# Gated heads: an output product ahead of its norm, a row sum of squares moved behind the next projection

## The chip, the cores and the metric

The kernel runs on one core of one Trainium2 chip. The metric is the device time of one execution in microseconds (us). Three timed runs of the kernel before gave 1868.71, 1867.40 and 1867.53 us: a median of 1867.53 us.

## The reference

One inference step of a one-layer backbone serves 128 context tokens and 512 latent tokens with the same weights: 640 columns of 1024 features, kept transposed (features on the partitions, tokens along the free axis). The layer is a SwiGLU block, a mixer and a second SwiGLU block. The mixer projects its input `h` to four retention heads and eight gated (HGRN2) heads:

```
q = silu(hq) * HG_DK**-0.5;  f = lb + (1-lb)*sigmoid(hf)     # one f per direction
of, ob = gla_scan(q, 1-f, iv, log f, s0)                     # forward, and flipped
o_hg = head_rms(of + flip(ob)) * hg_norm_w * silu(hog)       # head_rms: x * rsqrt(mean(x*x) + EPS)
```

The change lies in the gated heads, around `head_rms` and the gate, and where they hand over to the retention heads.

## The kernel before, in words

Every engine's instructions are written out by hand in program order, and the engines meet at semaphores; nothing plans the order. A weight slab is a tile of 128x1024 that SP loads into one of three slots. It is split into a rounded half `w_hi` (type fp32r) and a remainder `w_lo`, by ScalarE and VectorE (`split_hi_act`, `split_lo_dve`) in the gated heads and by GpSimd (`split_slab`) elsewhere. One projection (`project`) is 8 k tiles of 3 products of 2 halves of 320 columns: 48 matmuls on line 416, each of fp32r operands. It ends in one of two accumulators, `acc[0]` or `acc[1]`, which ScalarE copies out (`hg_evac`, `ret_evac`) before it is written again.

A gated head takes five slabs (two gates, query, output gate, values: `F_, B_, Q_, O_, V_`). `hg_body_pe` puts the pieces of head m between the k tiles of the five projections of head m+1: the transpose of the values (`hg_vt_pe`), eight score products (`hg_unit_pe`, units 0 to 7, line 1908), the key transposes, the state products, the output product (`hg_out_pe`, lines 1935 and 1940), and the row sum of squares (`hg_ss_pe`, line 1946), a product of ones with `o_sq` in plain fp32. Slab 4 (the values) and slab 0 of the head after use the same accumulator.

At the end of a head ScalarE runs sigmoids, a table load and `hg_start_act`'s tail (Ln of the gates, the square, the copy of slab 4, Ln of the keys), then Ln and Exp of the row sum, and waits for `hg_out` (line 1889's product) before it copies the transposed values out to `v_tok` (line 1683), which unit 0 needs, since it writes the same bank. VectorE runs `hg_start_dve`, the gated product (line 1883), the output gate (line 1824), ten scans (line 1829), the two key sums (lines 1833 and 1834), the four arguments of level 0 (lines 1748 to 1751) and the last product (line 1889). GpSimd has nothing to do between the first slabs of the gated heads and the second slabs of the retention heads. Head 0 is started by `hg_start_act(act, 0)` and `hg_sums_dve(dve, 0)`; then a loop runs heads 0 to 6, and head 7 is written out, with the retention's slabs in place of a next head's. The retention starts with `ret_rope_load`, `ret_swap_act` (eight DMAs issued by ScalarE) and `ret_turn_dve`.

Of the kernel before, what the change touches and what calls it, by code (L numbers as in the profile page):

```python
# [28 lines left out]
F32 = mybir.dt.float32  # L29
# [5 lines left out]
P = 128  # L35
# [171 lines left out]
def build(nc, d):  # L207

    ctx = ExitStack()
    with ctx:  # L210
# [77 lines left out]
        masks = sb("hg_masks", [P, LEVELS, P], U32, scope)  # L288
        s_fin, s_dec = sb("hg_sfin", [P, 2, P], F32, scope), sb("hg_sdec", [P, 2, NT], F32, scope)
# [1330 lines left out]
        hg_keyed = sem("hg_keyed")  # L1620
# [24 lines left out]
        def hg_start_act(act, h, squares=None, evac=None):  # L1645

            again = not (isinstance(h, int) and h == 0)
            if again:
                act.preload_act_table_set("sigmoid_and_others")
            else:  # L1650
                act.wait_ge(z_out, Z_SLABS[1])
            gates, keys = ((F_, g_f, 1.0), (B_, g_b, 1.0)), ((F_, k_f, -1.0), (B_, k_b, -1.0), (Q_, q, 1.0))
            order = gates + keys if again else keys + gates
            for src, dst, sc in order + ((O_, out_sig, 1.0),):
                if again and dst is g_f:
                    act.wait_ge(hg_scan, 2 * h)
                if again and dst is k_f:
                    act.wait_ge(hg_arg, N_ARG * h)
                if again and dst is q:
                    act.wait_ge(hg_qk, N_QK * h)  # L1660
                if again and dst is out_sig:
                    act.wait_ge(hg_og, h)
                acc_read(act, "hg", src, h)
                act.activation(dst[:], pre[:, src, :], ACT.Sigmoid, scale=sc).then_inc(hg_sig, 1)
                if not again and dst is k_b:
                    hg_evac(act, 0, V_)
            act.preload_act_table_set("natural_log_exp_and_others")
            for n, (g, after) in enumerate(((g_f, squares), (g_b, evac))):
                act.wait_ge(hg_gate, 2 * h + n + 1)
                act.activation(g[:], g[:], ACT.Ln, bias=lb[:, bass.ds(KT * n + h, 1)]).then_inc(hg_ln, 1)  # L1670
                if after:
                    after()
            act.wait_ge(hg_qk, N_QK * h + 1)
            for k in (k_f, k_b):
                act.activation(k[:], k[:], ACT.Ln).then_inc(hg_ln, 1)

        def hg_act(act, m, h, next_evac, slabs):

            split_hi_act(act, *slabs[0])
# [31 lines left out]
            def squares():  # L1711
# [3 lines left out]
                act.activation(o_sq[:], mix_r[0][:, 0:T], ACT.Square).then_inc(hg_osq, 1)  # L1715

            if h is not None:
                hg_start_act(act, h, squares, lambda: next_evac(4))
            else:
                act.preload_act_table_set("natural_log_exp_and_others")  # L1720
                squares()
                next_evac(4)
# [3 lines left out]
            act.activation(o_rstd[:], o_sq[:], ACT.Exp, scale=-0.5).then_inc(hg_rstd, 1)  # L1726

# [47 lines left out]

        def hg_slabs(h):
# [44 lines left out]
        def hg_sums_dve(dve, h):  # L1821

            dve.wait_ge(hg_sig, 6 * h + 6)
            dve.tensor_tensor(out_gate[:], pre[:, O_, :], out_sig[:], ALU.mult).then_inc(hg_og, 1)
            for n, g in enumerate((g_f, g_b)):
# [4 lines left out]
                last.then_inc(hg_scan, 1)  # L1830
            dve.wait_ge(hg_scan, 2 * h + 2)
# [7 lines left out]
        def hg_dve(dve, m, h, slabs):  # L1839
# [26 lines left out]
            for n in range(3):  # L1866
                for w in range(2):
# [7 lines left out]
                    last.then_inc(hg_state, 1)  # L1875
            if h is not None:
                hg_start_dve(dve, h)

            dve.wait_ge(hg_o, m + 1)
            dve.wait_ge(hg_osq, m + 1)  # L1880
            dve.wait_ge(hg_og, m + 1)
            dve.wait_ge(hg_out, m + 1)
            dve.scalar_tensor_tensor(out=o_gated[:], in0=mix_r[0][:, 0:T], scalar=small["hg_w"][:, bass.ds(m, 1)],
                                     in1=out_gate[:], op0=ALU.mult, op1=ALU.mult).then_inc(mixed[0], 1)
            dve.wait_ge(mixed[0], Uses.hg[0] + HG0 * (m + 1))
            if h is not None:
                hg_sums_dve(dve, h)
# [61 lines left out]
        def hg_body_pe(pe, m, name, i):  # L1949
# [4 lines left out]
            next_head(0)  # L1954
# [504 lines left out]
        def _(pe):  # L2459
# [15 lines left out]
            with pe.Fori(1, HG_HEADS) as h:  # L2475
                hg_body_pe(pe, h - 1, "hg", h)

            hg_body_pe(pe, HG_HEADS - 1, "ret", 0)
            project(pe, "ret", 5, 0, h_hi, h_lo)
# [48 lines left out]
        def _(act):  # L2528
# [20 lines left out]
            act.dma_start(masks[:].rearrange("p u t -> p (u t)"), d["masks"]).then_inc(masks_in, 16)  # L2549
            hg_start_act(act, 0)  # L2550
            act.wait_ge(hi_done, ST.index("hg", 2, 1))
            with act.Fori(1, HG_HEADS) as h:
# [186 lines left out]
```

## Time and profile before

| | us |
|---|---|
| median of 3 runs | 1867.53 |
| profiled execution | 1865.07 |
| its span in the trace | 1863.2 |
| PE busy | 1828.7 |
| DVE busy | 1352.5 |
| ACT busy | 727.9 |
| POOL busy | 392.3 |

The span runs from the first to the last instruction of the trace; 1.87 us of the profiled execution lie outside it. PE is TensorE, DVE VectorE, ACT ScalarE, POOL GpSimd, SP the engine that issues the loads. The gated heads take the stretch from about 523 to 941 us, the retention heads the stretch after it up to about 1150 us. In a timeline row the first number is the start, the second the length in us; in brackets stands how long the engine had been idle and what released it.

### The profile page before, as it was taken

The page shows a single profiled execution, that of the slowest core. Times are in us where ns is not written, and L with a number is a line of the kernel's source. Part 1 is how long each engine was busy: PE and PEld are TensorE (multiplying, and loading weights), DVE is VectorE, ACT ScalarE, POOL GpSimd, SP SyncE. Part 2 cuts the span into 40 slices and gives each one's busy share as a digit, 9 for nine tenths or more (in the row PEclk, how much of TensorE's full clock was granted, in tenths as well). Part 3 has the DMA queues.
Part 4 walks back from the last instruction along what each step waited for, and adds up shares of the span by engine and source line. Part 5 has one row for each costly group of instructions (what it writes and reads, how often), then busy time and mean ns, then how long its engine had stood idle before and what let it go on. Part 6 is the DMA issues. An engine that isn't in the chain of part 4 may idle for free.

```text
span 1863.2 us, 32237 instructions
## 1 busy us (share of the span) xinstructions
PE 1828.7 (98%) x12574; PEld 1797.2 (96%) x12574; DVE 1352.5 (73%) x2118; ACT 727.9 (39%) x1113; POOL 392.3 (21%) x206
## 2 busy tenths in 40 slices
PE   5999999999999999999999999999999999999997
PEld 1999999999999999999999999999999999999997
DVE  5778899985798888888856555644658778826855
ACT  4224433442376666666642224000135144403432
POOL 0450010005200000000035433555551600050010
PEclk9999999999999999999999999999999999999999
DMA  8333225121221111112152221333312422221312
GB/s 317 115 130 130 77 98 211 69 103 56 81 70 62 39 62 56 54 62 70 41 155 89 100 82 63 125 125 137 124 69 68 159 102 91 80 91 58 125 46 68
DMA packets 50455, 179.73 MB, mean 96 GB/s; under 512 B 6960, under 2 KB 11696, under 8 KB 45872
## 3 DMA queue, kind: packets, MB, share of 16 engines
q1 hardware_dynamic: 43776, 168.88, 25.8%
q10 hardware_dynamic: 6576, 9.43, 1.7%
q8 instruction: 71, 1.16, 0.3%
q14 instruction: 32, 0.26, 0.0%
HBM read 170.94 MB, written 4.72 MB: 94 GB/s over the span
## 4 chain that ended last, share of the span: by engine, by line
PE 91%; DVE 3%; ACT 3%; issue 1%; DMA 1%; ACTq 0%; SPq 0%; DVEq 0%
PE acc L416 54%; PE acc L1256 12%; PE mix L1256 9%; PE mix L1908 4%; PE acc L449 3%; PE acc L2064 2%; PE mix L521 1%; ACT x_norm L1460 1%; PE mix L1940 1%; PE mix L2274 1%; PE mix L1927 1%; PE mix L2258 1%; DMA ada_head<-ada_scale_dram 1%; PE mix L1935 0%; PE mix L2269 0%
## 5 line engine op out<-in xcount | busy, mean ns | idle before, releaser
L390 POOL TENSOR_SCALAR w_hi<-raw 128x1024 fp32r<-128x1024 f32 x101 | 127.5, 1262 | 1393.6 <-PE acc L416 729.2
L416 PE MATMUL acc<-h_hi,w_hi 128*128 128x320 f32 x1568 | 370.1, 317 | 5.3 <-DVE h_lo L757 4.4
L416 PE MATMUL acc<-h_hi,w_lo 128*128 128x320 f32 x1568 | 359.7, 310 | 0.0
L416 PE MATMUL acc<-h_lo,w_hi 128*128 128x320 f32 x1568 | 359.4, 310 | 0.0
L416 PEld LDWEIGHTS acc<-h_hi,w_hi 128*128 128x128 f32 x1568 | 261.1, 190 | 8.4 <-issue 5.2
L392 POOL TENSOR_TENSOR w_lo<-raw,w_hi 128x1024 fp32r<-128x1024 f32 x101 | 265.9, 2633 | 8.4
L416 PEld LDWEIGHTS acc<-h_hi,w_lo 128*128 128x128 f32 x1568 | 264.8, 189 | 0.0
L416 PEld LDWEIGHTS acc<-h_lo,w_hi 128*128 128x128 f32 x1568 | 264.7, 189 | 0.0
L416 PE MATMUL acc<-u_hi,w_hi 128*128 128x320 f32 x704 | 163.8, 310 | 1.9 <-DVE w_lo L406 1.0
L416 PE MATMUL acc<-u_hi,w_lo 128*128 128x320 f32 x704 | 163.5, 310 | 0.0
L416 PE MATMUL acc<-u_lo,w_hi 128*128 128x320 f32 x704 | 163.4, 310 | 0.0
L777 DVE SCALAR_TENSOR_TENSOR x<-acc,mod,x 128x128 f32<-128x128 f32 (+1 forms) x168 | 63.7, 433 | 120.3 <-PE acc L416 120.2
L1236 ACT ACTIVATE w_hi<-pair_sum 128x512 fp32r<-128x512 f32 x128 | 80.3, 632 | 149.6 <-DVE pair_sum L1222 58.8
L416 PEld LDWEIGHTS acc<-u_hi,w_hi 128*128 128x128 f32 x704 | 118.8, 188 | 4.0 <-DVE w_lo L406 2.0
L1256 PE MATMUL mix<-h_lo,w_hi 128*128 128x320 f32 x384 | 119.1, 310 | 0.0
L1256 PE MATMUL mix<-h_hi,w_lo 128*128 128x320 f32 x384 | 119.0, 310 | 0.0
L416 PEld LDWEIGHTS acc<-u_hi,w_lo 128*128 128x128 f32 x704 | 118.9, 189 | 0.0
L416 PEld LDWEIGHTS acc<-u_lo,w_hi 128*128 128x128 f32 x704 | 118.7, 188 | 0.1
L1256 PE MATMUL mix<-h_hi,w_hi 128*128 128x320 f32 x384 | 118.8, 309 | 0.0
L1256 PE MATMUL acc<-t_hi,w_hi 128*128 128x320 f32 x384 | 118.7, 309 | 0.0
L1256 PE MATMUL acc<-t_hi,w_lo 128*128 128x320 f32 x384 | 118.6, 309 | 0.0
L1256 PE MATMUL acc<-t_lo,w_hi 128*128 128x320 f32 x384 | 118.5, 309 | 0.0
(340 smaller groups left out, 3788.2 us busy)
## 6 DMA issues: line engine op xcount, KB each, us to landing
raw<-w_dram SPq DMA_DIRECT2D x176, 512.0 KB, 3.8
pair_raw<-wp_dram SPq DMA_DIRECT2D x32, 1024.0 KB, 4.8
ada_raw<-ada_dram SPq DMA_DIRECT2D x56, 512.0 KB, 4.2
ada_head<-ada_scale_dram SPq DMA_DIRECT2D x8, 512.0 KB, 15.2
ada_head<-ada_shift_dram SPq DMA_DIRECT2D x8, 512.0 KB, 15.3
x<-x_dram SPq DMA_DIRECT2D x2, 1280.0 KB, 9.2
ret_swap<-pre ACTq DMA_DIRECT2D x32, 80.0 KB, 4.1
y_dram<-x SPq DMA_DIRECT2D x16, 160.0 KB, 1.9
```

Source lines behind the costliest of these rows:

```text
L390: pool.tensor_scalar(w_hi[:, slot, :], raw[:, slot, :], 1.0, 1.0, ALU.mult, ALU.mult).then_inc(hi_done, 1)
L392: pool.tensor_tensor(w_lo[:, slot, :], raw[:, slot, :], w_hi[:, slot, :].bitcast(F32), ALU.subtract).then_inc(split_done, 1)
L416: last = pe.matmul(acc[g][:, b, 0:HT], w[:, s, k * P:(k + 1) * P], tile[:, b * HT:(b + 1) * HT], start=(k == 0 and n == 0), stop=(k == k_t ...
L449: last = pe.matmul(acc[g][:, b, 0:wide], w[:, s, k * P:(k + 1) * P], r[:, k, b * HT:b * HT + wide], start=(k == 0 and m == 0), stop=(k == ...
L521: last = pe.matmul(head_out[SC1][0:2, b, :], c_col[:, k, :], ada_head[:, KT + k, b * 512:(b + 1) * 512], start=(k == 0), stop=(k == KT - 1))
L777: last = dve.scalar_tensor_tensor(out=x[:, tile, lo:hi], in0=src, scalar=mod[:, part, tile, e:e + 1], in1=x[:, tile, lo:hi], op0=ALU.mult, ...
L1236: act.activation(w_hi[:, slot, lo:lo + HALF_W], pair_weight(j, kind), ACT.Copy).then_inc(pair_hi, 1)
L1256: last = pe.matmul(bank, w[:, slot, cols], t[:, k, :], start=(k == 0 and n == 0), stop=(k == HALF_K - 1 and n == 2))
L1460: last = act.activation(x_norm[:, tile, lo:hi], x_norm[:, tile, lo:hi], ACT.Identity, bias=mod[:, 6 * f - 6, tile, e:e + 1])
L1908: last = pe.matmul(mix_r[g][:, cols], ks[:, cols], qs[:, cols], start=True, stop=True)
L1927: last = pe.matmul(mix[w][:, 1, j * P:(j + 1) * P], k_tok[:, w, j, :], v_tok[:, c, :], start=True, stop=True)
L2064: last = pe.matmul(v_bank(c), r[:, k, cols], w[:, 0:3:2, k * P:(k + 1) * P], start=(k == 0 and n == 0), stop=(k == KT - 1 and n == 2))
```

## The change

The row sum of squares becomes a product of fp32r ones with a rounded part and a remainder of the squares (four matmuls in place of two plain fp32 ones). ScalarE makes the rounded part, GpSimd the remainder. On TensorE the product moves from the end of head m's body to behind k tile 5 of slab 0 in the body of head m+1 (for head 7: behind k tile 5 of the retention's slab 5); the first and last bodies are written out and the loop runs six times. The value slab is projected to its end before the output product. ScalarE copies slab 4 out right after the first Ln and squares after the last; it splits the next slab 2 before the Ln of the row sum. VectorE runs the scans before the gated product and the output gate after it. For head 7, slab 4 of the retention is copied out after Exp, and slab 5 before the rope loads.

```
+            act.activation(hg_ones[:], ones[:], ACT.Copy)      # once, ahead of hg_start_act(act, 0)
...
-            for n, (g, after) in enumerate(((g_f, squares), (g_b, evac))):
+            for n, g in enumerate((g_f, g_b)):
                 act.wait_ge(hg_gate, 2 * h + n + 1)
                 act.activation(g[:], g[:], ACT.Ln, bias=lb[:, bass.ds(KT * n + h, 1)]).then_inc(hg_ln, 1)
-                if after:
-                    after()
+                if evac and n == 0:
+                    evac()
             act.wait_ge(hg_qk, N_QK * h + 1)
             for k in (k_f, k_b):
                 act.activation(k[:], k[:], ACT.Ln).then_inc(hg_ln, 1)
+            if squares:
+                squares()
 
         def hg_act(act, m, h, next_evac, slabs):
 
-            split_hi_act(act, *slabs[0])
...
                 act.activation(o_sq[:], mix_r[0][:, 0:T], ACT.Square).then_inc(hg_osq, 1)
+                act.wait_ge(hg_osq, m + 1)
+                act.activation(o_sq_hi[:], o_sq[:], ACT.Copy).then_inc(hg_sqhi, 1)
...
                 squares()
-                next_evac(4)
+            if h is not None:
+                split_hi_act(act, "hg", 2, h + 1)
             act.wait_ge(hg_ss, m + 1)
...
             act.activation(o_rstd[:], o_sq[:], ACT.Exp, scale=-0.5).then_inc(hg_rstd, 1)
+            if h is None:
+                next_evac(4)
...
+        def hg_square_pool(pool, m):
+
+            pool.wait_ge(hg_sqhi, m + 1)
+            pool.tensor_tensor(o_sq_lo[:], o_sq[:], o_sq_hi[:].bitcast(F32), ALU.subtract).then_inc(hg_sqlo, 1)
...
-        def hg_sums_dve(dve, h):
-
-            dve.wait_ge(hg_sig, 6 * h + 6)
-            dve.tensor_tensor(out_gate[:], pre[:, O_, :], out_sig[:], ALU.mult).then_inc(hg_og, 1)
+        def hg_sums_dve(dve, h, between=None):
+
             for n, g in enumerate((g_f, g_b)):
...
                 last.then_inc(hg_scan, 1)
+            if between:
+                between()
+            dve.wait_ge(hg_sig, 6 * h + 6)
+            dve.tensor_tensor(out_gate[:], pre[:, O_, :], out_sig[:], ALU.mult).then_inc(hg_og, 1)
...
             if h is not None:
                 hg_start_dve(dve, h)
-            (the gated product of line 1883 and its waits)
-            if h is not None:
-                hg_sums_dve(dve, h)
+                hg_sums_dve(dve, h, gated)      # gated(): the same instruction and waits
+            else:
+                gated()
...
         def hg_ss_pe(pe, m):
-            pe.wait_ge(hg_osq, m + 1)
-            for b in range(2):
-                last = pe.matmul(mix[1][:, b, 0:HT], ones[:], o_sq[:, b * HT:(b + 1) * HT], start=True, stop=True)
+            pe.wait_ge(hg_sqlo, m + 1)
+            for n, part in enumerate((o_sq_hi, o_sq_lo)):
+                for b in range(2):
+                    last = pe.matmul(mix[1][:, b, 0:HT], hg_ones[:], part[:, b * HT:(b + 1) * HT], start=(n == 0), stop=(n == 1))
...
-            next_head(0)
+            next_head(0, range(0, 6))
+            if behind is not None:
+                hg_ss_pe(pe, behind)
+            next_head(0, range(6, 8))
...
-            next_head(4, range(3, 6))
+            next_head(4, range(3, 8))
             hg_out_pe(pe, m)
-            next_head(4, range(6, 8))
-            hg_ss_pe(pe, m)
...
+                    with pool.Fori(0, HG_HEADS) as m:
+                        hg_square_pool(pool, m)
...
+            hg_body_pe(pe, 0, "hg", 1)
+            with pe.Fori(2, HG_HEADS) as h:
+                hg_body_pe(pe, h - 1, "hg", h, h - 2)
+            hg_body_pe(pe, HG_HEADS - 1, "ret", 0, HG_HEADS - 2)
+            project(pe, "ret", 5, 0, h_hi, h_lo, ks=range(0, 6))
+            hg_ss_pe(pe, HG_HEADS - 1)
+            project(pe, "ret", 5, 0, h_hi, h_lo, ks=range(6, 8))
...
             hg_act(act, HG_HEADS - 1, None, lambda p: ret_evac(act, 0, p), RET_SLABS)
+            ret_evac(act, 0, 5)
             ret_rope_load(act)
             ret_swap_act(act, 0)
-            ret_evac(act, 0, 5)
```

## Rows read from the trace of the kernel before

**Rows 1.** The page: engine, busy us, share of the span, instructions.

```profile
PE 1828.7 (98%) x12574; PEld 1797.2 (96%) x12574; DVE 1352.5 (73%) x2118; ACT 727.9 (39%) x1113; POOL 392.3 (21%) x206
```

**Rows 2.** Waits of TensorE, whole span: us in total, times, longest.

```profile
PE mix L1908 <- DVE hg_qlev L1766: 1.4, 1, 1.4
PE acc L2064 <- ACT pre L2045: 0.7, 1, 0.7
```

**Rows 3.** The chain that ended last, two heads' row sums: start, us, what.

```profile
577.58 1.08 PE mix L1946 x4
...
629.38 1.08 PE mix L1946 x4
```

**Rows 4.** Timeline of TensorE around the end of head 0.

```profile
575.55 0.54 PE L416 MATMUL acc<-h_hi,w_hi 128*128 128x320 f32 x2
...
577.41 1.24 PE L1946 MATMUL mix<-hg_osquare,ones 128*128 128x320 f32 x4
...
588.00 1.29 PE L1908 MATMUL mix<-hg_q,hg_ksum 128*128 128x128 f32 x10
```

**Rows 5.** Timeline of ScalarE around the end of head 0.

```profile
575.68 0.83 ACT L1670 ACTIVATE hg_gf<-hg_gf,lb 128x640 f32<-128x640 f32 x1
...
576.41 0.69 ACT L1715 ACTIVATE hg_osquare<-mix 128x640 f32<-128x640 f32 x1
...
579.55 0.79 ACT L1724 ACTIVATE hg_osquare<-mix,eps 128x640 f32<-128x640 f32 x1
...
587.14 0.71 ACT L1683 ACTIVATE hg_v<-mix 128x640 f32<-128x640 f32 x1 [5.07 <-DVE o_hg L1889]
```

**Rows 6.** Timeline of VectorE around the end of head 0.

```profile
577.30 0.88 DVE L1883 SCALAR_TENSOR_TENSOR hg_ogated<-mix,in_hg_w,hg_outgate 128x640 f32<-128x640 f32 x1 [1.41 <-issue]
...
578.31 0.83 DVE L1824 TENSOR_TENSOR hg_outgate<-pre,hg_outsig 128x640 f32<-128x640 f32 x1
...
582.44 0.83 DVE L1833 TENSOR_TENSOR hg_kf<-hg_bf,hg_kf 128x640 f32<-128x640 f32 x1
...
584.13 0.49 DVE L1748 TENSOR_TENSOR hg_klev<-hg_bf,hg_kf 128x320 f32<-128x320 f32 x1
...
585.74 0.82 DVE L1889 TENSOR_TENSOR o_hg<-hg_ogated,hg_orstd 128x640 f32 x1
```

**Rows 7.** Line 2144, a rounding copy: ns min/median/max, first and last start.

```profile
L2144 ACT ACTIVATE ret_sq_hi<-ret_tmp x4: 738/739/740, 991.5 to 1146.5; 128x640 fp32r<-128x640 f32 x4
```

**Rows 8.** Timeline of TensorE at the first retention head's row sum.

```profile
996.75 0.31 PE L2282 MATMUL mix<-ret_sq_hi,ret_ones 128*128 128x320 f32 x1
...
997.34 0.46 PE L416 MATMUL acc<-h_hi,w_hi 128*128 128x320 f32 x2
```

**Rows 9.** Timelines of GpSimd and VectorE at the end of head 7.

```profile
945.11 2.40 POOL L392 TENSOR_TENSOR w_lo<-raw,w_hi 128x1024 fp32r<-128x1024 f32 x1
...
945.52 2.67 DVE L1889 TENSOR_TENSOR o_hg<-hg_ogated,hg_orstd 128x640 f32<-128x640 f32 x1 [5.30 <-ACT hg_orstd L1726]
```

**Rows 10.** Line 1121 on VectorE: ns min/median/max; one operand in PSUM.

```profile
L1121 DVE TENSOR_TENSOR u_full<-gate_a,acc x10: 820/822/825, 61.3 to 1495.0; 128x640 f32<-128x640 f32 x10
```

**Rows 11.** Timelines of ScalarE and VectorE at the start of head 0.

```profile
528.77 0.83 ACT L1670 ACTIVATE hg_gf<-hg_gf,lb 128x640 f32<-128x640 f32 x1
...
529.64 1.69 DVE L1829 TENSOR_TENSOR_SCAN hg_bf<-ones,hg_gf 128x128 f32<-128x128 f32 x5
```

**Rows 12.** Timeline of ScalarE where the retention heads start.

```profile
939.27 1.28 ACT L2045 ACT_TABLE_LOAD   x1
...
948.23 0.34 ACTq L2004 DMA_DIRECT2D cos<-cos_dram  x1
...
965.40 1.30 ACT L2045 ACTIVATE pre<-acc 128x640 f32<-128x640 f32 x2
```

**Rows 13.** Timeline of TensorE, first projection of the second retention head.

```profile
948.31 1.25 PE L2234 MATMUL mix<-ident,pre 128*128 128x128 f32 x10
949.32 0.54 PE L416 MATMUL acc<-h_hi,w_hi 128*128 128x320 f32 x2
```

More of the change, by code:

```diff
@@ L288, in build @@
         masks = sb("hg_masks", [P, LEVELS, P], U32, scope)
+        o_sq_hi, o_sq_lo, hg_ones = sb("hg_sqhi", [P, T], F32R, scope), sb("hg_sqlo", [P, T], F32R, scope), sb("hg_ones", [P, P], F32R, scope)
         s_fin, s_dec = sb("hg_sfin", [P, 2, P], F32, scope), sb("hg_sdec", [P, 2, NT], F32, scope)
@@ L1619, in build @@
         hg_vt, hg_sin_ld, hg_dec, hg_fin = (sem("hg_" + n) for n in ("vt", "sin", "dec", "fin"))
-        hg_keyed = sem("hg_keyed")
+        hg_keyed, hg_sqhi, hg_sqlo = sem("hg_keyed"), sem("hg_sqhi"), sem("hg_sqlo")
         N_ARG = LEVELS + 2
@@ L1875, in hg_dve, with gated @@
                     last.then_inc(hg_state, 1)
+            def gated():
+                dve.wait_ge(hg_o, m + 1)
+                dve.wait_ge(hg_osq, m + 1)
+                dve.wait_ge(hg_og, m + 1)
+                dve.wait_ge(hg_out, m + 1)
+                dve.scalar_tensor_tensor(out=o_gated[:], in0=mix_r[0][:, 0:T], scalar=small["hg_w"][:, bass.ds(m, 1)],
+                                         in1=out_gate[:], op0=ALU.mult, op1=ALU.mult).then_inc(mixed[0], 1)
+                dve.wait_ge(mixed[0], Uses.hg[0] + HG0 * (m + 1))
             if h is not None:
                 hg_start_dve(dve, h)
[L1879 to L1885, printed above, removed]
-            if h is not None:
-                hg_sums_dve(dve, h)
+                hg_sums_dve(dve, h, gated)
+            else:
+                gated()
             dve.wait_ge(hg_rstd, m + 1)
@@ L1943, in hg_ss_pe, with hg_body_pe @@
         def hg_ss_pe(pe, m):
-            pe.wait_ge(hg_osq, m + 1)
-            for b in range(2):
-                last = pe.matmul(mix[1][:, b, 0:HT], ones[:], o_sq[:, b * HT:(b + 1) * HT], start=True, stop=True)
+            pe.wait_ge(hg_sqlo, m + 1)
+            for n, part in enumerate((o_sq_hi, o_sq_lo)):
+                for b in range(2):
+                    last = pe.matmul(mix[1][:, b, 0:HT], hg_ones[:], part[:, b * HT:(b + 1) * HT], start=(n == 0), stop=(n == 1))
             last.then_inc(hg_ss, 1)
-        def hg_body_pe(pe, m, name, i):
+        def hg_body_pe(pe, m, name, i, behind=None):
             def next_head(p, ks=None):
                 project(pe, name, p, i, h_hi, h_lo, ks=ks)
-            next_head(0)
+            next_head(0, range(0, 6))
+            if behind is not None:
+                hg_ss_pe(pe, behind)
+            next_head(0, range(6, 8))
             hg_vt_pe(pe, m)
@@ L2474, in _ @@
             project(pe, "hg", 4, 0, h_hi, h_lo, tiles_done=(hlo_done, TILES[1, None]))
[L2475 to L2479, printed above, removed]
+            hg_body_pe(pe, 0, "hg", 1)
[5 more added lines that the diff above has]
+            project(pe, "ret", 5, 0, h_hi, h_lo, ks=range(6, 8))
             ret_vt_pe(pe, 0)
@@ L2549, in _ @@
             act.dma_start(masks[:].rearrange("p u t -> p (u t)"), d["masks"]).then_inc(masks_in, 16)
+            act.activation(hg_ones[:], ones[:], ACT.Copy)
             hg_start_act(act, 0)
             act.wait_ge(hi_done, ST.index("hg", 2, 1))
+            split_hi_act(act, "hg", 2, 1)
             with act.Fori(1, HG_HEADS) as h:
```

## The prediction

> **What bounds the kernel now.** First the page's table of engines: TensorE is busy 98% of the span, the others far less [rows 1]. That alone does not say that shortening TensorE pays, so next come its waits: in the gated heads TensorE waited for VectorE once, 1.4 us at a score product, which is in head 0, and where the retention starts once for ScalarE, 0.7 us [rows 2]. Between head 0 and head 7 there is no entry. The chain of waits gives the period of a head, 629.38 - 577.58 = 51.80 us [rows 3]. Last the three timelines around a head's end, for how near the others come. They come very near: ScalarE's copy of the transposed values ends at 587.14 + 0.71 = 587.85 [rows 5], and unit 0, which writes the same bank, starts at 588.00 [rows 4]. That copy had waited 5.07 us for VectorE's last product of the head, which ran from 585.74 to 586.56 [rows 5, 6]. So the tail of a head is a second path, ScalarE to VectorE to ScalarE to unit 0, with about 0.1 us to spare behind TensorE. A change there is worth what both paths allow.
>
> **The change, part by part.** All times in one head's frame, the end of head 0 in the trace of before.
>
> TensorE's own work. The row sum took 1.08 us [rows 3]; the same product in the new form stands in the retention heads, four matmuls from 996.75 to 997.34, 0.59 us [rows 8]. So TensorE has 0.49 us a head less to do. The output product and the last two k tiles of slab 4 (575.55 to 577.41, 1.86 us [rows 4]) only change places. Slab 0 starts where the row sum did, at 577.4, and if nothing else were late, unit 0 would start at 587.5. One wait is now close: slab 0 needs slab 4 copied out. ScalarE copies after the first Ln, which the next instruction followed 0.73 us after its start (575.68 to 576.41), so at 576.41; taken as long as the square, also a read of 640 columns of the product banks, it ends at 577.10 [rows 5]. That leaves 0.3 us; I charge nothing, and if the cover went it would cost its own lateness on a path that is not the longer one (below).
>
> The new chain for the remainder. ScalarE's instructions between 575.68 and 579.55 are the same six in another order (Ln, copy, Ln, Ln, Ln, square), so the square now ends near 579.65 in place of 577.10 [rows 5]. The rounding copy takes 0.74 us [rows 7]: 580.4. GpSimd then starts after about 0.2 us (the gap from the square's end to the gated product, 577.10 to 577.30 [rows 5, 6], an estimate for another engine). A difference of two tiles of 1024 took it 2.40 us [rows 9]; 640/1024 of that is 1.50 us, so it ends near 582.1. TensorE wants the remainder six k tiles after 577.4: two of them took 1.86 us, so 6 take 5.3 to 5.6, and it is 582.7 or later. It is in time, by 0.6 us.
>
> What GpSimd does to VectorE. The scans cannot start before the first Ln ends, 576.51 [rows 5]; ten scans are what stood between the output gate and the first key sum, 582.44 - 578.31 less the gate's own 0.8, 3.3 us [rows 6], so they end near 579.85. The gated product starts then, 0.2 us after the square as before, and the output gate 1.01 us later (577.30 to 578.31 [rows 6]): 580.9. At that moment GpSimd is 0.3 us into its difference. The trace shows what follows: at the end of head 7 a product of two SBUF tiles that takes VectorE 0.82 us [rows 6] was stretched to 2.67 us, and ended 0.68 us after GpSimd's difference (945.11 + 2.40 = 947.51, 945.52 + 2.67 = 948.19) [rows 9]. With one operand in the product banks it is not stretched: line 1121 keeps to 820 to 825 ns in all its ten places, GpSimd working beside it or not [rows 10]. The gated product is of that kind and goes on; the output gate reads two SBUF tiles and is held until 582.1, ending at 582.8. From there the order is as before: key sums 1.69 us (582.44 to 584.13), arguments 1.61 us (584.13 to 585.74) [rows 6], so the last product starts near 582.7 + 3.3 = 586.0 and not at 585.74. Unit 0 follows it as it did the copy of before: 587.85 + 0.27 + 0.05 = 588.17, against 588.00. The norm's Ln and Exp, behind a row sum that ends near 583.3, are done near 585.1 and are not last. So the 0.49 us that TensorE saves are not seen, and each of the seven bodies that follow a gated head gets about 0.17 us longer: +1.2 us. Bounds: if the output gate were not held, the last product would start near 585.1, unit 0 would be TensorE's own 587.5, and a body would be 0.5 us shorter; if GpSimd came later than the output gate, 0.6 us longer (rival 2). I take the value between, since by the rows GpSimd leads by 0.3 us.
>
> Here the Trainium skill has a figure: GPSIMD Engine Reference, section 2.1, gives about 2.5 cycles an element as the floor of a two-input elementwise operation, and its section 1 a clock of 1.2 GHz; by that, as an estimate, the difference takes 1.33 us, unit 0 comes back to 588.0 and the seven bodies add nothing, so that the sum below would be +1.5 us. The trace's 2.40 us for 1024 columns is about an eighth above that figure (2.13 us), and I go by the trace.
>
> Head 0. Its scans waited for Ln alone: Ln ran from 528.77 to 529.60, the first scan started at 529.64 [rows 11], and the output gate ran in that Ln's shadow. Behind the scans the gate's 0.74 us (0.83 long, the next instruction 0.1 us inside it [rows 6]) stand on the way to the first level's operands, for which TensorE already waits 1.4 us [rows 2]. Nothing hides it: +0.74 us. The one copy of ones (0.3 us or so on ScalarE) falls before sigmoids whose reader is held up by GpSimd's first split anyway; I charge nothing, at most 0.3.
>
> Where the retention starts. ScalarE copies its slab 4 after Exp now. The second retention head's first projection started at 949.32, after slab 5 and transposes of 1.0 us from 948.31 [rows 13]; with the row sum 0.49 us shorter it could start at 948.8. Between the row sum and that point now lie two k tiles and the transposes, 2.8 us, so the row sum ends at 946.0, and 0.2 us later begin Ln (0.8) and Exp (0.75 us, taken as the rounding copy's [rows 5, 7]): 947.8. Silu needs a table load, 1.28 us, and the copy 0.7 us [rows 12], so slab 4 is out near 949.8. TensorE waits 1.0 us for that accumulator, and the projection starts near 949.85: the row sum's gain here is gone, +0.5 us. The second path is ScalarE's: the last product of head 7 ends near 948.9, behind a GpSimd split again (0.85 us with its wait behind Exp's 947.8, and at most as long as the split holds it), and not at 948.19 [rows 9], the rope loads leave then and not at 948.23, and eight swap DMAs, the tables and the copy at 965.40 [rows 12], for which TensorE waited 0.7 us [rows 2], follow with the same distance: +0.75 us, the larger of the two, which I take. Bounds: -0.3 if that chain has slack that I don't see (the copy of slab 5 leaves it), +2.1 if the DMA issues wait for the copies ahead of them on ScalarE.
>
> On the same point the Trainium skill, ScalarE: Activation LUTs, "What ACT_TABLE_LOAD costs" and the term table-set, gives about 2.7 us for a table load; by that TensorE would get its accumulator 1.4 us later and the sum would be about +3.6 us. The load of this stretch took 1.28 us in the trace [rows 12], so the trace decides.
>
> **Sum.** 7 x 0.17 + 0.74 + 0.75 = +2.7 us. The profiled execution, from which the durations come, took 1865.07 us (span 1863.2 and 1.87 around it), 2.5 us under the median of the three runs; the sum is a difference and goes onto the median: 1867.5 + 2.7 = 1870.2 us.
>
> **Rivals.** 1. The two engines do not collide, because GpSimd is quicker or VectorE has its gate done: each body is 0.49 us shorter, 7 x -0.49 + 0.74 + 0.75 = -1.9 us, 1865.6. For it: the instructions before the output gate might run late enough for GpSimd to be through. Against: the stretched row at the end of head 7. 2. Slower: GpSimd comes after the output gate has begun. It then starts at that gate's end, 581.7, runs to 583.2, and holds the first key sum; the last product comes 3.2 us after that, at 586.4, and unit 0 at 588.6: 7 x 0.58 + 1.5 = +5.5 us, 1873.0. It decides when GpSimd's start lags the rounding copy by more than 0.5 us; against it is the 0.2 us that I assume. 3. The edit does all it can: eight times 0.49 to 0.57 (the k tile behind a plain fp32 product starts 0.08 us late, and that goes too), with head 0 and the retention's start covered: -4.3 us, 1863.2. Against it is that head 0 has no cover at all.
>
> **How the numbers follow.** Chances: forecast 0.45, rival 1 0.2, rival 2 0.25, rival 3 0.1. What a measurement can tell from no change is 0.2%, 3.7 us. The forecast's own range, with 0.1 to 0.2 us a body either way and the bounds of the retention's start, is +0.5 to +4.5, 1868.0 to 1872.0. The range 1865.0 to 1873.6 takes in rivals 1 and 2 and leaves out rival 3 and the far side of rival 2. Faster by over 0.2% is most of rival 3 and a little of rival 1, 0.1; slower is rival 2 and the forecast's upper end, 0.3; the rest, 0.6, is no change.
>
> **What would show it.** In the profile after: the output gate (line 1824's product) stretched to about 1.9 us in the loop's heads, with GpSimd's difference beside it; the period between two units 0 near 52.0 us and TensorE idle some 0.7 us before unit 0, released by the copy of the values; TensorE's wait in head 0 grown from 1.4 to 2.1 us; a wait of about 1.0 us before the second retention head's first projection. I am wrong if the output gate keeps its 0.82 us, if the first key sum is the stretched one, or if the period is 51.3 us.

## The result, and the profile after

The changed kernel took 1874.19 us (median of six runs, 1869.95 to 1875.62) beside 1867.43 us for the kernel before (six runs): a ratio of 1.0037, interval 1.0027 to 1.0047, so +5.0 to +8.8 us. Slower was the side forecast, but by 2.7 us; the median lies 0.6 us above the range.

The profiled execution after took 1871.22 us (span 1869.4, before 1863.2): +6.2 us in the traces. The page's table of engines after, which answers [rows 1], shows TensorE with 2.1 us less to do, GpSimd with 13 us more, and the span longer all the same:

```profile
PE 1826.6 (98%) x12574; PEld 1796.7 (96%) x12574; DVE 1355.9 (73%) x2118; ACT 730.7 (39%) x1119; POOL 405.2 (22%) x214
```

TensorE's waits in the trace after (us in total, times, longest) answer [rows 2]:

```profile
PE mix L1924 <- ACT hg_v L1685: 4.0, 7, 0.6
PE acc L2082 <- ACT pre L2063: 3.0, 1, 3.0
PE mix L1924 <- DVE hg_qlev L1773: 1.8, 1, 1.8
...
PE acc L417 <- ACT pre L2063: 0.8, 1, 0.8
...
PE mix L2260 <- DVE ret_rot L2192: 0.6, 1, 0.6
```

Seven waits at unit 0 are new (4.0 us; the row counts from the modelled end of the matmul before, and by start times a body loses 0.84 us there, see the early values below), the value product's grew from 0.7 to 3.0, head 0's from 1.4 to 1.8, and two small ones are new at the retention's start. To turn waits into time, set positions of the same work side by side, each line less what the lines above it hold:

| where | before, us | after, us | the change's part | forecast |
|---|---|---|---|---|
| 45 us, ahead of any edit | 45.13 | 45.51 | +0.38, not the change's | 0 |
| head 0: unit 0, then its first level | 534.52, 539.85 | 535.10, 540.87 | +0.20, not shown to be the change's, and +0.44 | 0, +0.74 |
| unit 0 from body to body (1 to 7) | every 51.825 | every 52.037 | +0.21 each, 7 of them +1.5 | 7 x 0.17 = +1.2 |
| body 7's output product at its old place (after: 939.72 less 1.78 for the two k tiles now ahead of it) to the value product | 935.44 to 966.16, 30.72 | 937.94 to 972.41, 34.47 | +3.75 | +0.75 |

They sum to 0.38 + 0.20 + 0.44 + 1.5 + 3.75 = 6.3 against 6.2 in the spans. The bodies and head 0's first level are near the size forecast; the last term is not.

**The end of head 0 after**, all engines in one timeline (start, us, engine, line; in brackets the idle time before and what ended it), answering [rows 4 to 6]:

```profile
580.01 0.69 ACT L1717 ACTIVATE hg_osquare<-mix 128x640 f32<-128x640 f32 x1
...
580.74 0.74 ACT L1719 ACTIVATE hg_sqhi<-hg_osquare 128x640 fp32r<-128x640 f32 x1
...
580.91 0.88 DVE L1895 SCALAR_TENSOR_TENSOR hg_ogated<-mix,in_hg_w,hg_outgate 128x640 f32<-128x640 f32 x1
...
581.55 1.57 POOL L1786 TENSOR_TENSOR hg_sqlo<-hg_osquare,hg_sqhi 128x640 fp32r<-128x640 f32 x1 [54.83 <-ACT hg_sqhi L1719]
...
581.91 1.89 DVE L1844 TENSOR_TENSOR hg_outgate<-pre,hg_outsig 128x640 f32<-128x640 f32 x1
...
583.71 0.47 PE L1963 MATMUL mix<-hg_sqhi,hg_ones 128*128 128x320 f32 x2
583.72 0.81 DVE L1847 TENSOR_TENSOR hg_kf<-hg_bf,hg_kf 128x640 f32<-128x640 f32 x1
...
587.01 0.82 DVE L1905 TENSOR_TENSOR o_hg<-hg_ogated,hg_orstd 128x640 f32 x1
...
588.41 0.70 ACT L1685 ACTIVATE hg_v<-mix 128x640 f32<-128x640 f32 x1 [2.33 <-DVE o_hg L1905]
...
589.16 0.60 PE L1924 MATMUL mix<-hg_q,hg_ksum 128*128 128x128 f32 x3 [0.58 <-ACT hg_v L1685]
```

GpSimd's difference runs from 581.55 to 583.12. The output gate (line 1844), two SBUF operands, starts 0.36 us into it and takes 1.89 us in place of 0.83 [rows 6]; the gated product, with an operand in the product banks, began before the difference and keeps its 0.88. All that follows on VectorE is late by that, o_hg is done at 587.83, ScalarE copies the values behind it, and unit 0 waits 0.58 us.

**The retention's start.** ScalarE's own order in the trace before (rows that were not read for the prediction):

```profile
956.12 0.45 ACTq L2010 DMA_DIRECT2D o_ret<-rows_dram  x1
...
958.00 1.28 ACT L2017 ACT_TABLE_LOAD   x1
959.30 0.70 ACT L2017 ACTIVATE ret_qrows<-o_ret,log_gam 128x128 f32<-128x128 f32 x2
```

and in the trace after:

```profile
951.28 0.34 ACTq L2022 DMA_DIRECT2D cos<-cos_dram  x1
...
958.91 0.45 ACTq L2028 DMA_DIRECT2D o_ret<-rows_dram  x1
...
960.79 1.28 ACT L2035 ACT_TABLE_LOAD   x1
965.55 0.69 ACT L2035 ACTIVATE ret_qrows<-o_ret,log_gam 128x128 f32<-128x128 f32 x2 [3.48 <-DMA o_ret<-rows_dram]
```

The line to read is the first Exp of the retention's tables (line 2017 before, 2035 after). Before, it follows its table load at once. After, ScalarE stands 3.48 us for the transfer of the rows. From that Exp on the chain is rigid: 959.30 to 966.16 before, 965.55 to 972.41 after, 6.86 us both times, and 6.85 to 6.89 in every kernel below. So the +3.75 us is the lateness of one transfer: ScalarE's 3.48 us of waiting for it, and 0.27 us by which ScalarE was later without it. The transfer's own row, issues from 935 to 975 us (KB each, median us from issue to landing), before and then after:

```profile
o_ret<-rows_dram ACTq DMA_DIRECT2D x1, 128.0 KB, 2.9
```

```profile
o_ret<-rows_dram ACTq DMA_DIRECT2D x1, 128.0 KB, 6.6
```

Measured from the output product, it was issued 0.29 us later than before (20.68 to 20.97) and landed 3.7 us later on top. What lay on the queues instead: GpSimd's stream after,

```profile
944.38 1.56 POOL L1786 TENSOR_TENSOR hg_sqlo<-hg_osquare,hg_sqhi 128x640 fp32r<-128x640 f32 x1 [48.98 <-ACT hg_sqhi L1719]
945.90 1.04 POOL L391 TENSOR_SCALAR w_hi<-raw 128x1024 fp32r<-128x1024 f32 x1
```

and SyncE's loads before and after:

```profile
944.18 0.33 SPq L382 DMA_DIRECT2D raw<-w_dram  x1
...
947.67 5.01 SPq L382 DMA_DIRECT2D raw<-w_dram  x2
```

```profile
949.59 0.33 SPq L383 DMA_DIRECT2D raw<-w_dram  x1
...
953.63 3.81 SPq L383 DMA_DIRECT2D raw<-w_dram  x2
```

GpSimd takes its work in order. The eighth difference waits for the last head's rounding copy until 944.38 and holds the first retention split behind it, which began at 940.49 before and 945.90 now, 2.9 us later behind the output product. SyncE's next weight load, 512 KB, leaves 0.2 us after the end of a split in both traces (after: 947.03 + 2.39 = 949.42, the load at 949.59), so the loads moved too; the last of the pair left at 952.35 before (947.67 + 5.01 - 0.33), 3.8 us ahead of the rows' transfer, and at 957.11 after, 1.8 us ahead.

### The profile page after: what moved, and what is told of

Read it like the earlier page. It is cut to its first block, busy times and chain, and to the rows that moved or that the text cites. A ratio compares the mean times of both kernels' runs of the same rounds, so it can differ in the third digit from the quotient of the medians.

```text
span 1869.4 us, 32268 instructions
## 1 busy us (share of the span) xinstructions
PE 1826.6 (98%) x12574; PEld 1796.7 (96%) x12574; DVE 1355.9 (73%) x2118; ACT 730.7 (39%) x1119; POOL 405.2 (22%) x214
## 4 chain that ended last, share of the span: by engine, by line
PE 84%; ACT 6%; DVE 5%; issue 3%; DMA 1%; ACTq 1%; DVEq 0%; SPq 0%
PE acc L417 49%; PE acc L1257 12%; PE mix L1257 9%; PE mix L1924 4%; PE acc L450 3%; PE acc L2082 2%; PE mix L522 1%; ACT x_norm L1461 1%; PE mix L2292 1%; PE mix L2276 1%; ACT w_hi L401 1%; DMA ada_head<-ada_scale_dram 1%; DVE hg_pb L1839 1%; ACT L1650 0%; PE mix L2287 0%
```

## The experiments

Two theories for the +3.75 us: **A**, GpSimd's order (the loads that follow its splits lie on the small transfers); **B**, ScalarE's order (slab 4 copied out behind Exp, later issues). And for the bodies: the output gate held while GpSimd works, against a chain that is longer as such. "After" and "before" are the kernels that each is built from. Every ratio is to runs of the kernel before on the same chip: 1866.16 us for split first, narrow difference, early values and gate first; 1866.31 for held split, copy out first, the early values in the kernel before and all three; 1866.86 for issue later and for the earlier row sum.

**Split first** (after; GpSimd's first retention split ahead of the last difference).

```
-    with pool.Fori(0, HG_HEADS) as m:
+    with pool.Fori(0, HG_HEADS - 1) as m:
         hg_square_pool(pool, m)
...
+    split_slab(pool, "ret", 0, 1)
+    hg_square_pool(pool, HG_HEADS - 1)
+    for p in range(1, 6):
+        split_slab(pool, "ret", p, 1)
...
-                    with pool.Fori(1 if name == "ret" else 0, steps) as i:
+                    with pool.Fori(2 if name == "ret" else 0, steps) as i:
```

> The changed kernel, but GpSimd splits the first slab of the second retention head before it forms the last gated head's remainder. Theory A (the held-up split delays SP's weight loads by some 5 us, and these then lie on top of the rope, swap and table DMAs): the loads at 949.6 and 953.6 us come some 3 to 5 us earlier relative to TensorE, the tables land before ScalarE needs them, TensorE's wait of 3.0 us before the second retention head's value product falls to 1.0 or less and the span is 2 to 3 us shorter than the changed kernel's, 1866.4 to 1867.4 us. Theory B (ScalarE issues those DMAs later because Exp, two copies and a table load come first): the wait stays at 2.5 to 3.5 us, span within 0.5 us of the changed kernel's 1869.4. Both: the 0.6 us waits before unit 0 in the gated heads stay.

1869.14 us, ratio 1.0018 (1.0008 to 1.0028). The bodies keep their 52.03 us and 4.0 us of waits. The rope loads leave as late as after (cos 13.36 us behind the output product, 13.34 after), the loads of weights earlier, and the rows land in time; SyncE, ScalarE and the transfer in this kernel:

```profile
942.93 0.33 SPq L383 DMA_DIRECT2D raw<-w_dram  x1
...
948.65 5.54 SPq L383 DMA_DIRECT2D raw<-w_dram  x2
```

```profile
958.74 0.45 ACTq L2028 DMA_DIRECT2D o_ret<-rows_dram  x1
...
962.09 0.70 ACT L2035 ACTIVATE ret_qrows<-o_ret,log_gam 128x128 f32<-128x128 f32 x2
```

```profile
o_ret<-rows_dram ACTq DMA_DIRECT2D x1, 128.0 KB, 3.3
```

No wait stands in the Exp's row, the value product starts at 968.95, 31.95 us behind the output product instead of 34.47. TensorE's wait there is 1.4 us, more than the 1.0 that theory A had named. With ScalarE's order unchanged, 2.5 of the 3.75 us went: theory A for that part. The traces of the other kernels go the same way, with one exception (the table in the last section). The other 1.2 us remain with later and slower issues (the rows' transfer leaves at 21.74, before at 20.68).

**Held split** (before; the first retention split held until head 7's Exp, to get A's lateness without the rest of the change).

```
     split_hg(pool)
+    pool.wait_ge(hg_rstd, HG_HEADS)
     pool.wait_ge(hi_done, ST.index("ret", 0, 1))
```

> The kernel before with one added wait: GpSimd's first split of the second retention head waits for the last gated head's Exp (it began at 940.5 us, Exp ended at 945.4). Nothing else is moved. Theory A (a late split sends SP's weight loads onto the rope, swap and table DMAs): the loads come 5 us later, the tables or swaps land 3 to 4 us later, TensorE's wait of 0.7 us at the second retention head's value product grows to 2.5 to 4 us, the span by 2 to 3.5 us to about 1865.5 to 1866.7. Theory B (the later copies and issue on ScalarE are what the retention's start lost): no change, 1863.2 within 0.5.

1866.04 us, 0.9998 (0.9989 to 1.0007): theory A's number missed. The trace says why; VectorE's last product and then ScalarE:

```profile
946.15 0.83 DVE L1889 TENSOR_TENSOR o_hg<-hg_ogated,hg_orstd 128x640 f32<-128x640 f32 x1 [5.31 <-ACT hg_orstd L1726]
```

```profile
947.02 0.34 ACTq L2004 DMA_DIRECT2D cos<-cos_dram  x1
...
960.42 0.69 ACT L2017 ACTIVATE ret_qrows<-o_ret,log_gam 128x128 f32<-128x128 f32 x2 [2.60 <-DMA o_ret<-rows_dram]
```

The transfer was slow here also (5.7 us from issue to landing), and ScalarE stood 2.60 us for it. But with GpSimd held, head 7's last product ran in 0.83 us, not 2.67 [rows 9], so the rope loads left 1.8 us earlier behind the output product than before, and this paid for the landing: 31.22 us to the value product, +0.5. So a late load cost little here, where the issue behind it was early; that the early issue is the reason was argued from this trace, and the next run, meant to test it, did not.

**Held split, issue later** (that kernel, with ScalarE's copy of ones cut in eleven, so that the rope loads would leave later).

```
-    act.activation(r_ones[:], ones[:], ACT.Copy)
+    for b in range(0, P, 12):
+        act.activation(r_ones[:, b:min(b + 12, P)], ones[:, b:min(b + 12, P)], ACT.Copy)
```

> The kernel before with the retention's first split held as in the held-split run, and with ScalarE's copy of the ones ahead of the rope loads cut into eleven pieces, so that the rope loads leave some 2 us later than in that run, about as late behind the last output product as in the kernel before or a little later. Theory: the late weight loads cost only where the rope loads, swaps and tables are not early. Then the stretch from body 7's output product to the value product, 31.2 us in the held-split run, is 33 us or more, TensorE's wait at the value product is 2.3 us or more, and the median is 1.5 to 2.5 us over the held-split run's. Rival: the loads' time is of no account and only the issue counts; the issue is then no later than in the kernel before by more than 0.5 us, and the stretch stays below 32 us, the wait at or below 1.3 us.

1866.53 us, 1.0000 (0.9991 to 1.0009), 31.26 us to the value product. It tells nothing of the theories, since the edit did not do what it was for; ScalarE's timeline:

```profile
947.00 0.21 ACT L2003 ACTIVATE ret_ones<-ones 128x12 fp32r<-128x12 f32 x1 [0.96 <-DVE o_hg L1889]
947.05 0.34 ACTq L2005 DMA_DIRECT2D cos<-cos_dram  x1
```

The issue left 0.05 us after the first piece started, ahead of the other ten. Late load and late issue together, without the rest of the change, were thus not measured apart from the kernel after itself.

**Copy out first** (after; slab 4 of the retention copied out right behind the rounding copy, theory B's undoing).

```
     squares()
+    next_evac(4)
+    act.preload_act_table_set("natural_log_exp_and_others")
...
-    if h is None:
-        next_evac(4)
```

> The changed kernel with the retention's slab 4 copied out right behind the last rounding copy, before Ln (with the tables for Ln and Exp loaded after it). TensorE's wait of 0.8 us before the second retention head's first projection goes. If that head's value product is bound by the DMAs behind the last product (theory A), the 0.8 us comes back there, 3.0 growing to 3.5 to 4.0, and the span stays at 1869.4 within 0.5. If the late copy was a loss of its own, the span falls by 0.8.

1873.49 us, 1.0042 (1.0026 to 1.0057). The wait of 0.8 us before the second head's projection is gone, the one at the value product 3.4 instead of 3.0, and the stretch 33.82 against 34.47. The rows' transfer still takes 5.9 us. So the late copy that I had priced as a path of its own was hidden behind the transfer, almost whole. It gets 0.65 us at most, and the transfer, 0.7 us quicker than after, accounts for as much. The issues left as late as after (the rows' transfer at 21.00 us), so this run does not test that half of theory B.

**Narrow difference** (after; GpSimd forms the remainder of 64 of the 640 columns. This kernel leaves out the rest, and its second pair of matmuls reads the rounded part again, so its norms differ).

```
-    pool.tensor_tensor(o_sq_lo[:], o_sq[:], o_sq_hi[:].bitcast(F32), ALU.subtract).then_inc(hg_sqlo, 1)
+    pool.tensor_tensor(o_sq_lo[:, 0:64], o_sq[:, 0:64], o_sq_hi[:, 0:64].bitcast(F32), ALU.subtract).then_inc(hg_sqlo, 1)
...
-    for n, part in enumerate((o_sq_hi, o_sq_lo)):
+    for n, part in enumerate((o_sq_hi, o_sq_hi)):
```

> The changed kernel with GpSimd's remainder on 64 of the 640 columns; the second pair of matmuls reads the rounded part again (the norm is computed from that, all else is as before). Port theory (GpSimd's 1.57 us difference stretches VectorE's output gate from 0.82 to 1.89 us): the gate falls to 0.8 to 1.0 us, the seven waits of 0.58 us before unit 0 go to 0 or 0.1, the period of a head falls by 0.5 to 0.6 us, the span by some 4 us to about 1865.4. Rival (the new order alone, scans first and the gated product behind the square, is what makes the last product late): the waits stay above 0.4 us and the span stays within 1 us of the changed kernel's 1869.4.

1867.28 us, 1.0005 (0.9996 to 1.0014). Same chain, same order, a short difference on GpSimd:

```profile
584.22 0.82 DVE L1844 TENSOR_TENSOR hg_outgate<-pre,hg_outsig 128x640 f32<-128x640 f32 x1
...
590.73 1.02 PE L1924 MATMUL mix<-hg_q,hg_ksum 128*128 128x128 f32 x7
```

The gate is back at 0.82 us, unit 0 waits for nothing, and the period is 51.27 us in place of 52.04. So the bodies' loss is the gate stretched by GpSimd's difference, not the longer chain. Seven such bodies make over 5 us; the profiled execution, the slowest of the eleven, is 2.3 us shorter than after's (part of that is the clock, last section). At the retention's start the rows landed in 3.3 us and ScalarE did not wait for them, yet the value product came 33.79 us behind the output product. VectorE's last product ran beside a GpSimd split:

```profile
947.32 2.24 DVE L1905 TENSOR_TENSOR o_hg<-hg_ogated,hg_orstd 128x640 f32<-128x640 f32 x1 [5.92 <-ACT hg_orstd L1731]
```

so the rope loads left after 14.77 us and the rows' transfer after 22.69. Late and slow issues alone, the half of theory B that the copy out first leaves untested, can thus lose nearly as much there (3.07 us over the kernel before) as a late landing.

**Early values** (after; the copy of the transposed values no longer waits for the head's last product).

```
-    act.wait_ge(hg_out, m + 1)
     act.dma_start(s_in[:], d["s_hg"][m]).then_inc(hg_sin_ld, 16)
```

> The changed kernel without ScalarE's wait for the head's last product ahead of the state load and the copy of the transposed values (the order that it keeps comes from the output product's semaphore, which ScalarE has waited for in the head before). If the path over the last product to unit 0 is what bounds a body: the copy comes right behind the transposes, the seven waits of 0.58 us go, a body gets 0.5 to 0.6 us shorter and the span about 4 us, to 1865.4, though the output gate stays stretched to 1.9 us. Rival (the next bound is right behind: the first level's operands, unit 1): half of it comes back as a wait at unit 1, span 1867 or more.

1867.40 us, 1.0009 (1.0000 to 1.0018). The gate is stretched as before, and it costs nothing:

```profile
581.08 1.57 POOL L1785 TENSOR_TENSOR hg_sqlo<-hg_osquare,hg_sqhi 128x640 fp32r<-128x640 f32 x1 [54.81 <-ACT hg_sqhi L1718]
...
581.44 1.89 DVE L1843 TENSOR_TENSOR hg_outgate<-pre,hg_outsig 128x640 f32<-128x640 f32 x1
...
587.96 1.27 PE L1923 MATMUL mix<-hg_q,hg_ksum 128*128 128x128 f32 x10
```

The period is 51.20 us, 0.62 under the kernel before. That is what the edit is worth to TensorE when the path ScalarE, VectorE, ScalarE, unit 0 is cut. The retention's start stays (34.34 us, wait 3.0). The period is 0.84 us under after's 52.04, though the waits at unit 0 were 0.58 us each.

**The same in the kernel before**:

```
-    act.wait_ge(hg_out, m + 1)
     act.dma_start(s_in[:], d["s_hg"][m]).then_inc(hg_sin_ld, 16)
```

> The kernel before without ScalarE's wait for the head's last product ahead of the copy of the values. In that kernel TensorE was never late at unit 0, so its path alone should bound a body: period 51.8 us and span as before, 1863.2 within 0.5, though the copy comes a microsecond earlier. If the span fell by 2 us or more, the path over the last product would have bound that kernel too and not TensorE.

1866.37 us, 1.0000 (0.9991 to 1.0009), period 51.825 as ever: before, TensorE alone set the body, and the second path truly had its small reserve. Its value product came after 31.98 us, though nothing there was changed; the rows' transfer took 4.4 us. One trace of that place is good to some 1.3 us.

**Gate first** (after; in head 0 the output gate ahead of the scans).

```
+    def gate():
+        dve.wait_ge(hg_sig, 6 * h + 6)
+        dve.tensor_tensor(out_gate[:], pre[:, O_, :], out_sig[:], ALU.mult).then_inc(hg_og, 1)
+
+    if not between:
+        gate()
     for n, g in enumerate((g_f, g_b)):
...
         between()
-    dve.wait_ge(hg_sig, 6 * h + 6)
-    dve.tensor_tensor(out_gate[:], pre[:, O_, :], out_sig[:], ALU.mult).then_inc(hg_og, 1)
+        gate()
```

> The changed kernel with the output gate ahead of the scans in head 0 alone. If the gate behind the scans is what head 0 lost: TensorE's wait for the first level's operands falls from 1.8 us back to 1.3 to 1.5, and the span by 0.4 to 0.7 us; all other waits stay. Rival (head 0 lost by the copy of ones on ScalarE): the wait stays at 1.8.

1871.25 us, 1.0028 (1.0018 to 1.0039). TensorE's wait in head 0 is 1.2 us in place of 1.8, and the rest is as after (period 52.035, wait at the value product 2.9). The gate's place is worth 0.6 us there, more than the 0.44 that the change lost at that point.

**All three** (after with split first, gate first and early values; the diffs are those above).

> The changed kernel with three edits together: the retention split ahead of the last remainder, the output gate ahead of the scans in head 0, no wait for the last product ahead of the copy of the values. If the three losses are separate they add: -3 (retention's start), -0.6 (head 0), -4 (bodies) from the changed kernel's 1869.4, so a span near 1862 us, 1 to 2 us under the kernel before; the period of a head 51.2 us. If they overlap, 1863 to 1865.

1862.96 us, 0.9983 (0.9974 to 0.9992): faster than both kernels. TensorE waits no longer at unit 0; 1.7 us stay at the value product, 1.2 in head 0 and 0.8 before the second retention head's projection. The period is 51.20 us.

**All three, and the last row sum two k tiles earlier.**

```
-    project(pe, "ret", 5, 0, h_hi, h_lo, ks=range(0, 6))
+    project(pe, "ret", 5, 0, h_hi, h_lo, ks=range(0, 4))
     hg_ss_pe(pe, HG_HEADS - 1)
-    project(pe, "ret", 5, 0, h_hi, h_lo, ks=range(6, 8))
+    project(pe, "ret", 5, 0, h_hi, h_lo, ks=range(4, 8))
```

> The kernel of the three edits together (split first, gate first, early values) with the last gated head's row sum behind four instead of six k tiles of the next slab. Theory: the chain behind that row sum (Ln, Exp, last product, rope loads, swap DMAs, copy of the retention's slab) sets the 1.7 us wait at the value product, and the row sum 1.8 us earlier moves that chain by as much. Its wait falls to 0.5 us or less, the 0.8 us wait before the second retention head's projection goes too, the span is 1860 to 1860.8 us and the median about 1861.5 us. Rival: the transfers and the tables behind the issues, not their start, set it; then the wait stays at 1.3 us or more and the time stays at 1863 us. A third way: the remainder is not there after four k tiles, and TensorE waits for GpSimd before the row sum.

1864.08 us, 0.9985 (0.9976 to 0.9994): no gain, the rival's case. (The profiled execution, 1866.40 us, is the slowest of the eleven.) The rope loads left 0.7 us earlier behind the output product than in the kernel with all three, and the wait of 0.8 us is gone; but the rows' transfer took 5.7 us against 2.9 there, with the last weight load 4.3 us ahead of it (4.7 there), and the stretch was 33.25 us against 32.31. ScalarE stood for it:

```profile
957.67 0.70 ACT L2039 ACTIVATE ret_qrows<-o_ret,log_gam 128x128 f32<-128x128 f32 x2 [2.13 <-DMA o_ret<-rows_dram]
```

Here the transfer, not its start, set this place; with the three edits alone no wait stands in the Exp's row (957.34), so there the issues did. Some of the loads (0.11 MB) still moved beside the rows here and none in the kernel with all three (table in the last section); whether that makes the whole 2.8 us stays open.

## Why the prediction was wrong

**The bodies: right.** The output gate stretched to 1.89 us (forecast about 1.9), GpSimd 0.36 us ahead of it (0.3), unit 0 waiting 0.52 to 0.58 us for the copy of the values (0.7), and +0.21 us a body (0.17). The narrow difference shows the cause, the early values that it mattered by that one path. The difference itself took 1.56 us, 1.50 forecast from [rows 9]. By the floor that the Trainium skill gives in GPSIMD Engine Reference, section 2.1, an estimate of 1.33 us, unit 0 would have been back at its old place; the trace's 1.56 us lies above that floor, and unit 0 was later.

One reading behind this was right by luck. [rows 10] was said to show that an operand in the product banks keeps VectorE from being stretched, "GpSimd working beside it or not". In all ten places of line 1121 GpSimd was beside it, and each time with a rounding of one operand, never with a difference. Other rows of the trace before do show it: line 1318, one operand in the product banks, starts inside a difference four times and is never stretched, and line 1332, two SBUF tiles of the same size, does so twice and takes 2.69 and 2.71 us:

```profile
L1318 DVE TENSOR_TENSOR square<-square,mix x16: 812/816/822, 202.3 to 1793.8; 128x640 f32<-128x640 f32 x16
L1332 DVE TENSOR_TENSOR square<-square x16: 818/819/2711, 205.8 to 1796.0; 128x640 f32<-128x640 f32 x16
```

What I had too small is TensorE's own gain, 0.49 to 0.57 us a body; with the cover removed it is 0.62 (51.825 to 51.20).

**Head 0: right in place, 0.74 forecast, 0.44 measured** at the first level. With the gate moved ahead, 0.6 us came back. The 0.20 us ahead of it can't be put down to the copy of ones: from the first position (45 us) to unit 0 it is 489.39 us before and 489.59 after, but also 489.59 in the kernel before with early values, which has no such copy, and 489.40 with split first, which has it.

**Where the retention starts: the step that failed.** "the rope loads leave then and not at 948.23, and eight swap DMAs, the tables and the copy at 965.40 [rows 12], for which TensorE waited 0.7 us [rows 2], follow with the same distance: +0.75 us", with +2.1 as the upper bound. The loads left 0.55 us later behind the output product, as said. The distance did not stay: the rows' transfer landed 6.6 us after its issue and not 2.9, and the term was +3.75. I had followed VectorE and ScalarE into that stretch and put the last difference only where VectorE meets it; I had not asked what stands behind it in GpSimd's own order, nor which loads of SyncE follow GpSimd's splits. Putting the first split ahead of the difference, with the rope loads left where they were, took 2.5 us of it back (the transfer 3.3 us). The bound of 2.1 was for another mechanism and did not hold this one. The second path that I priced, ScalarE's copy of slab 4 behind Exp, was there (0.79 us, 1.0 forecast; its table load 1.28 us as in [rows 12], the copy 0.02 us behind it), but the transfer covered it. Two of the working's own sums are off by little and decide nothing: 947.8 and 0.85 us make 948.65 and not 948.9, and with a table load 1.4 us longer the sum would be about +3.8 and not +3.6. The figure of about 2.7 us for a change of tables (the Trainium skill, ScalarE: Activation LUTs, "What ACT_TABLE_LOAD costs") is not borne out by these rows (950.33 + 1.28 = 951.61, the copy at 951.63).

With 3.75 in that term's place the sum would have been 1.2 + 0.74 + 3.75 = +5.7 us, 1873.2; the interval is +5.0 to +8.8. The other terms are near enough that this one makes the miss. Not settled: how the 1.2 us that the split's place does not explain divide between later issues and the spread of single traces (1.3 us in the kernel before with early values).

## What to carry to other kernels

An instruction put at the end of an engine's list can wait for its data and hold everything behind it in that list; so follow each queue past the new instruction, and then the loads on other queues that are released by what was held. A small transfer's landing time is not its own property: read issue and landing for each, and ask which large loads will leave just ahead of it. When an engine's path has 0.1 us to spare, look for the wait that joins it to the other path, since taking that one away (here the values' copy) was worth more than shortening either.

## What the runs showed of the hardware

**The clock after a wait.** TensorE's granted clock was 1.00 around the value product in the profiled run after, but not in all kernels: where TensorE had just stood 2.7 to 3.3 us there, three of the profiled runs (narrow difference, early values, the earlier row sum) fell to the lower of the two levels, 1.2 GHz, for about 3 to 7 us (what is missing from 1.00 in their slices, at half speed). After like waits (3.0 us after, 2.9 with gate first, 3.4 with copy out first) the three other traces show no fall. The kernel with the earlier row sum, by stretches of 4 us (busy us of each engine, then granted clock, DMA share, GB/s):

```profile
960.00:964.00 4.00, 1.24 (x12) 0.99 (x10) 3.35 (x8) 3.97 (x11) 2.96 (x2) 0.95 0.01 2
964.00:968.00 4.00, 3.47 (x16) 3.47 (x17) 4.00 (x10) 1.07 (x2) 0.00 (x0) 0.50 0.91 300
968.00:972.00 4.00, 4.00 (x26) 4.00 (x26) 2.36 (x4) 0.00 (x0) 0.00 (x0) 0.70 0.50 126
```

and TensorE's rows there, 0.41 us for what takes 0.28 at full clock:

```profile
964.53 0.58 PE L2086 MATMUL acc<-w_hi,h_hi 128*128 128x256 f32 x1 [3.29 <-ACT pre L2067]
...
965.34 0.41 PE L2086 MATMUL acc<-w_hi,h_hi 128*128 128x256 f32 x1
```

The kernel with all three edits had its value product at 964.19 and this one at 964.53, yet the first retention row sum came at 994.77 and 997.76 and the spans are 1861.8 and 1864.5: some 2.4 us went there. The narrow difference fell also in head 0 after its wait of 1.8 us (0.72 from 540 to 544 us). Of the six runs after, the two with a mean clock of 0.997 and 0.998 took 1871.22 and 1869.95 us, the four with 0.995 took 1874.08 to 1875.62. That fits a fall of this kind in most runs and would explain why the median lies 3 us above the profiled run; no profile of the kernel after shows it, so it is argued and not shown. A rival stands: the kernel before, without such a wait, has its median 2.4 us above its profiled run too, and its 28 runs beside split first took 1868.31 to 1868.85 us at 0.995 and 1864.75 to 1867.02 at 0.997. What the traces do show is that a long wait can cost more than its length.

**A transfer behind loads.** The 128 KB of rows landed in 2.9 to 6.6 us from the same queue. What goes with it is how much of SyncE's loads was still moving while the rows were under way, by the rows of the DMA queues from issue to landing (packets, MB, share of 16 engines; q1 carries SyncE's loads), before and then after:

```profile
q1 hardware_dynamic: 2, 0.00, 0.7%
```

```profile
q1 hardware_dynamic: 170, 0.59, 33.6%
```

| kernel | last weight load ahead of the rows' issue, us | q1 beside the rows, MB | issue to landing, us |
|---|---|---|---|
| before; before with early values | 3.8; 3.8 | 0.00; 0.00 | 2.9; 4.4 |
| split first; narrow difference; all three | 4.9; 4.4; 4.7 | 0.01; 0.02; 0.00 | 3.3; 3.3; 2.9 |
| all three, earlier row sum | 4.3 | 0.11 | 5.7 |
| after; gate first; early values; copy out first | 1.8 each | 0.59; 0.59; 0.57; 0.56 | 6.6; 6.5; 6.4; 5.9 |
| held split; held split, issue later | 0.7; 0.8 | 0.97; 0.88 | 5.7; 5.6 |

In the six kernels whose loads were late the transfer took 5.6 us or more, in the others 4.4 or less, with the earlier row sum as the exception. The amount beside it does not set the time by itself (0.97 MB and 5.7 us, 0.59 MB and 6.6 us).

**ScalarE's issues run ahead of its copies.** The rope load of the eleven pieces left 0.05 us after the first of them had started, ahead of the other ten.
